# GpSimd's share of a mixer taken over by VectorE and ScalarE, and a last stage in five groups

### What does this kernel compute?

```python
def trunk_layer(x, p, conv_hist, gla_s0, lw):
    ...
    x = x + 0.5 * swiglu(rms_norm(x, n_f1), wg1, wu1, wd1)
    h = rms_norm(x, n_mix) @ w_in
    u_a, v_a, b_b, c_b, x_b, q_c, k_c, v_c, r_c, g_low = jnp.split(h, SPLIT_IDX, axis=-1)
    y_a, v_rows = gmlp_mix(u_a, v_a, w_s, b_s)                     # u * (W_s LN(v) + b)
    y_b, conv_new = short_conv(b_b, c_b, x_b, conv_hist, conv_w)   # b * conv3(c * x)
    y_c, s_new = gla_mixer(q_c, k_c, v_c, r_c, g_low, ...)         # rms_norm(o) * silu(r)
    x = x + jnp.concatenate([y_a, y_b, y_c], axis=-1) @ w_o
    x = x + 0.5 * swiglu(rms_norm(x, n_f2), wg2, wu2, wd2)
    gate = jax.nn.sigmoid(rms_norm(x, n_ple) @ w_ple_gate)
    x = x + gate * (p.astype(x.dtype) @ w_ple_proj)
    return x, conv_new, s_new, v_rows
...
    y_prompt = rms_norm(xp, final_norm)
```

### What was edited?

GpSimd no longer makes lo's or products after its masks. Its eight lo's of the mixer and output projection, and two of the last stage, go to VectorE. The products go there too: `c` is scaled once, by a square of `r` that ScalarE makes, in place of twice, and `b` is scaled in place of the convolution's result; two copies of the convolution's state go to ScalarE. The lo's of the units R and the convolution stand earlier in VectorE's list, and TensorE takes the units X[1] and R[0] earlier; three units of the second gated layer, in place of two, are begun before the first sum of squares. The last stage has five groups of 2, 2, 2, 1 and 1 tiles in place of three of 3, 3 and 2; ScalarE makes the squares and the final gains of the first four. Context lines are cut.

```diff
-    POOL_UNITS = U_R[3:] + U_B[:1] + U_U[1:] + U_WO[1:2] + U_WO[3::2] + U_FF[1:2] + U_PG[5::2]
...
-    def lo_by_pool(n):
-        return n in POOL_UNITS
     def lo_count(n):
-        return sum(lo_by_pool(m) == lo_by_pool(n) for m in range(n + 1))
+        return n + 1
...
         PROJ = [(range(0, 3), 0), (range(3, 6), 1), (range(6, 8), 2)]
-        GROUPS = [(range(0, 3), 3), (range(3, 6), 0), (range(6, 8), 6)]
+        GROUPS = [(range(0, 2), 3), (range(2, 4), 5), (range(4, 6), 0), (range(6, 7), 2), (range(7, 8), 7)]
...
-            def pool_lo(n):
-                pool.wait_ge(w_hi, n + 1)
-                pool.tensor_tensor(lo_of(n)[:], wst[n % NS][:], hi_of(n)[:].bitcast(F32), ALU.subtract
-                                   ).then_inc(w_lo_pool, 1)
             pool.wait_ge(mix_in, MIX_IN)
...
-            pool.wait_ge(r_set, 2)
-            for done, raw, scaled in ((U_Q, q_raw, q_scaled), (U_VA, va_raw, va_scaled)):
-                own_added(pool, done[-1])
-                pool.tensor_tensor(raw[:], raw[:], r_own(2), ALU.mult).then_inc(scaled, 1)
-            own_added(pool, U_C[-1])
-            pool.tensor_tensor(c_sb[:], c_sb[:], r_own(2, RH), ALU.mult).then_inc(mix_scaled, 1)
-            pool.wait_ge(mix_scaled, 1)
-            pool.tensor_tensor(c_sb[:], c_sb[:], r_own(2, RH), ALU.mult).then_inc(mix_scaled, 1)
-            own_added(pool, U_X[-1])
-            pool.wait_ge(mix_scaled, 2)
-            pool.tensor_tensor(zp[:, :, 2:2 + DEC], c_sb[:, :, dec], zx_sb[:, :, dec], ALU.mult)
-            pool.tensor_tensor(zp[:, :, DEC + 4:ZW], c_sb[:, :, own], zx_sb[:, :, own], ALU.mult)
-            first = COL["state_conv"]
-            pool.tensor_copy(zp[:, :, 0:1], cols[:, first:first + 2].unsqueeze(2))
-            pool.tensor_copy(zp[:, :, 1:2], cols[:, first + 2:first + 4].unsqueeze(2))
-            pool.tensor_tensor(zp[:, :, DEC + 3:DEC + 4], c_sb[:, :, R:R + 1], zx_sb[:, :, R:R + 1], ALU.mult)
-            pool.tensor_tensor(zp[:, :, DEC + 2:DEC + 3], c_sb[:, :, R + 1:R + 2], zx_sb[:, :, R + 1:R + 2], ALU.mult
-                               ).then_inc(zp_set, 1)
-            pool.wait_ge(gm_set, 2)
-            pool.tensor_tensor(gm[:], gm[:], r_own(2), ALU.mult).then_inc(mix_scaled, 1)
-            pool_lo(U_R[3])
-            pool.wait_ge(conv_set, 6)
-            pool.tensor_tensor(conv[:, :, 0:DEC], conv[:, :, 0:DEC], r[:, dec].unsqueeze(1).broadcast_to([P, 2, DEC]), ALU.mult)
-            pool.tensor_tensor(conv[:, :, DEC + 2:RH], conv[:, :, DEC + 2:RH],
-                               r[:, own].unsqueeze(1).broadcast_to([P, 2, OWN]), ALU.mult).then_inc(mix_scaled, 1)
-            pool_lo(U_B[0])
-            own_added(pool, U_R[-1])
-            pool.tensor_tensor(rg[:], rg[:], r_own(HEADS), ALU.mult).then_inc(rg_scaled, 1)
-            pool_lo(U_U[1])
-            pool_lo(U_WO[1])
-            own_added(pool, U_B[-1])
-            pool.wait_ge(mix_scaled, 4)
-            pool.tensor_tensor(y[:, 2:4, dec], conv[:, :, 0:DEC], b_sb[:, :, dec], ALU.mult)
-            pool.tensor_tensor(y[:, 2:4, own], conv[:, :, DEC + 2:RH], b_sb[:, :, own], ALU.mult).then_inc(yb_set, 1)
-            own_added(pool, U_U[-1])
-            pool.tensor_tensor(y[:, 0:2, :], gm[:], u_sb[:], ALU.mult).then_inc(ya_set, 1)
-            for n in U_WO[3::2] + U_FF[1:2]:
-                pool_lo(n)
-            for n in U_PG[5::2]:
-                pool_lo(n)
...
                                ).then_inc(ke_n_set, 1)
+            first = COL["state_conv"]
+            for tap in range(2):
+                act.activation(zp[:, :, tap:tap + 1], cols[:, first + 2 * tap:first + 2 * tap + 2].unsqueeze(2), ACT.Copy)
+            act.activation(r_squared[:], r[:, 0:RH], ACT.Square).then_inc(conv_ready, 1)
             split_hi(U_C[1])
...
                 act.activation(ln[0:w, i, 9:10], ln[0:w, i, 8:9], ACT.Exp, scale=-0.5).then_inc(ln_inv, 1)
-            split_hi(U_R[0])
-            split_hi(U_R[1])
+            for n in U_R:
+                split_hi(n)
+            split_hi(U_B[0])
...
             act.activation(o_sq[:], o_t[:], ACT.Square, scale=float(DV) ** -0.5).then_inc(osq_set, 1)
-            split_hi(U_R[2])
             act.wait_ge(om_full, 1)
...
                            ).then_inc(om_log, 1)
-            split_hi(U_R[3])
             act.wait_ge(om_log, 1)
             act.activation(o_r[:], o_r[:], ACT.Exp, scale=-0.5).then_inc(om_set, 1)
-            split_hi(U_B[0])
             split_hi(U_B[1])
...
             split_hi(U_PG[4])
+            def gate_sigmoid(g):
+                cs = slice(GROUPS[g][0][0], GROUPS[g][0][-1] + 1)
+                act.wait_ge(tg_set, g + 1)
+                act.activation(tg[:, cs, :], tg[:, cs, :], ACT.Sigmoid).then_inc(tg_sig, 1)
+            gate_sigmoid(0)
+            split_hi(U_PG[5])
             unit_made(act, U_PJ[1])
...
                                ).then_inc(pj_set, 1)
-            split_hi(U_PG[5])
             split_hi(U_PG[6])
-            def gate_sigmoid(g):
+            split_hi(U_PG[7])
+            def squares_and_gains(g):
                 cs = slice(GROUPS[g][0][0], GROUPS[g][0][-1] + 1)
-                act.wait_ge(tg_set, g + 1)
-                act.activation(tg[:, cs, :], tg[:, cs, :], ACT.Sigmoid).then_inc(tg_sig, 1)
-            split_hi(U_PG[7])
-            gate_sigmoid(0)
+                act.wait_ge(x4_set, g + 1)
+                act.activation(sq_own[:, cs, :], x_own[:, cs, :], ACT.Square, scale=float(D) ** -0.5).then_inc(sqo_set, 1)
+                for j in GROUPS[g][0]:
+                    act.activation(xgain[:, j, :], x_own[:, j, :], ACT.Copy, scale=col("final_norm", j)
+                                   ).then_inc(xgain_set, 1)
+            squares_and_gains(0)
             for g in range(1, len(GROUPS)):
                 gate_sigmoid(g)
+                if g < len(GROUPS) - 1:
+                    squares_and_gains(g)
             act.preload_act_table_set(LN_EXP)
...
+            def z_products():
+                own_added(dve, U_X[-1])
+                dve.wait_ge(mix_scaled, 1)
+                dve.tensor_tensor(zp[:, :, 2:2 + DEC], c_sb[:, :, dec], zx_sb[:, :, dec], ALU.mult)
+                dve.tensor_tensor(zp[:, :, DEC + 4:ZW], c_sb[:, :, own], zx_sb[:, :, own], ALU.mult)
+                dve.tensor_tensor(zp[:, :, DEC + 3:DEC + 4], c_sb[:, :, R:R + 1], zx_sb[:, :, R:R + 1], ALU.mult)
+                dve.tensor_tensor(zp[:, :, DEC + 2:DEC + 3], c_sb[:, :, R + 1:R + 2], zx_sb[:, :, R + 1:R + 2], ALU.mult
+                                  ).then_inc(zp_set, 1)
             def short_convolution():
...
+            own_added(dve, U_Q[-1])
+            dve.tensor_tensor(q_raw[:], q_raw[:], r_own(2), ALU.mult).then_inc(q_scaled, 1)
             dve.wait_ge(q_zero, 1)
...
             add_halves(U_VA[1])
+            own_added(dve, U_VA[-1])
+            dve.tensor_tensor(va_raw[:], va_raw[:], r_own(2), ALU.mult).then_inc(va_scaled, 1)
             split_lo(U_X[0])
...
                                   ALU.subtract, ALU.mult).then_inc(va_n_set, 1)
+            split_lo(U_R[0])
+            split_lo(U_R[1])
...
             add_halves(U_C[1])
-            split_lo(U_R[0])
+            split_lo(U_R[2])
             add_halves(U_X[0])
-            split_lo(U_R[1])
+            dve.wait_ge(own_sum, OWN_UNITS.index(U_C[1]) + 1)
+            dve.wait_ge(conv_ready, 1)
+            dve.tensor_tensor(c_sb[:], c_sb[:], r_squared[:].unsqueeze(1).broadcast_to([P, 2, RH]), ALU.mult
+                              ).then_inc(mix_scaled, 1)
+            split_lo(U_R[3])
             add_halves(U_X[1])
-            split_lo(U_R[2])
+            z_products()
+            split_lo(U_B[0])
+            short_convolution()
...
             add_halves(U_R[0])
-            short_convolution()
+            dve.wait_ge(gm_set, 2)
+            dve.tensor_tensor(gm[:], gm[:], r_own(2), ALU.mult).then_inc(mix_scaled, 1)
+            split_lo(U_B[1])
             add_halves(U_R[1])
...
                                          ).then_inc(o_normed, 1)
+            split_lo(U_U[0])
             add_halves(U_R[2])
-            split_lo(U_B[1])
             add_halves(U_R[3])
-            split_lo(U_U[0])
-            add_halves(U_B[0])
-            split_lo(U_WO[0])
+            own_added(dve, U_R[-1])
+            dve.tensor_tensor(rg[:], rg[:], r_own(HEADS), ALU.mult).then_inc(rg_scaled, 1)
+            split_lo(U_U[1])
             dve.wait_ge(o_normed, HEADS)
...
             y_part_share(0)
+            add_halves(U_B[0])
+            split_lo(U_WO[0])
             add_halves(U_B[1])
...
             y_part_lo(0)
+            own_added(dve, U_B[-1])
+            dve.tensor_tensor(b_sb[:], b_sb[:], r_own(2), ALU.mult).then_inc(mix_scaled, 1)
+            dve.wait_ge(conv_set, 6)
+            dve.wait_ge(mix_scaled, 3)
+            dve.tensor_tensor(y[:, 2:4, dec], conv[:, :, 0:DEC], b_sb[:, :, dec], ALU.mult)
```

(67 more changed lines are left out.)

### What did one profiled run look like?

How to read it: one execution, slowest core, us unless ns; L and a number is a source line. 1 busy time by engine, 2 the same in 40 slices (tenths; PEclk the granted TensorE clock), 3 DMA queues, 4 the chain that set the end, 5 groups by cost and what they waited for, 6 DMA issues and landing times. The chain is left out here.

```text
span 998.2 us, 13078 instructions; the slowest of 8 cores (989.0 to 998.2 us)
## 1 busy us (share of the span) xinstructions
PE 959.1 (96%) x4998; PEld 818.0 (82%) x4998; DVE 752.8 (75%) x1073; ACT 440.4 (44%) x621; POOL 45.4 (5%) x46
## 2 busy tenths in 40 slices
PE   5999999999999999999999999999999979999996
PEld 4888888888888888877787787776889878999996
DVE  3879776776777677679759768888705698999886
ACT  3844333333334333354326225355414436666653
POOL 0000000000000000000000000000002452000002
PEclk8999999999999999999999999999999969999998
DMA  8205318315315315366538218135112348999990
GB/s 226 97 16 158 116 49 236 117 42 158 116 43 158 109 50 157 100 189 208 200 105 275 85 40 244 64 109 156 40 42 87 105 158 200 292 280 269 278 273 23
DMA packets 40093, 141.51 MB, mean 142 GB/s; under 512 B 4896, under 2 KB 7904, under 8 KB 34528
## 3 DMA queue, kind: packets, MB, share of 16 engines
q1 hardware_dynamic: 39888, 140.66, 46.3%
q10 hardware_dynamic: 144, 0.03, 0.0%
HBM read 119.64 MB, written 21.03 MB: 141 GB/s over the span
## 5 line engine op out<-in xcount | busy, mean ns | idle before, releaser
L2087 PE MATMUL ps<-op_hi,wr_hi 128*128 128x512 f32 x840 | 329.6, 392 | 9.3 <-DVE wr_lo L1307 4.0
L2087 PE MATMUL ps<-op_hi,wr_lo 128*128 128x512 f32 x840 | 327.6, 390 | 0.0
L2087 PE MATMUL ps<-op_lo,wr_hi 128*128 128x512 f32 x840 | 327.5, 390 | 0.0
L2087 PEld LDWEIGHTS ps<-op_hi,wr_hi 128*128 128x128 f32 x840 | 158.0, 188 | 49.3 <-DVE x L1463 9.7
L2087 PEld LDWEIGHTS ps<-op_hi,wr_lo 128*128 128x128 f32 x840 | 158.0, 188 | 33.1
L2087 PEld LDWEIGHTS ps<-op_lo,wr_hi 128*128 128x128 f32 x840 | 158.1, 188 | 32.4
L873 ACT ACTIVATE wr_hi<-wr_raw 128x512 fp32r<-128x512 f32 (+1 forms) x124 | 76.0, 618 | 165.1 <-DVE wr_raw L1316 65.3
L2177 PE MATMUL ps<-xhl,wh 128*128 128x268 f32 (+2 forms) x336 | 87.6, 350 | 8.2 <-POOL wl L784 3.7
L1307 DVE TENSOR_TENSOR wr_lo<-wr_raw,wr_hi 128x512 fp32r<-128x512 f32 (+1 forms) x124 | 81.0, 671 | 8.6 <-ACT wr_hi L873 4.0
L1463 DVE SCALAR_TENSOR_TENSOR x<-ps,x 128x512 f32<-128x512 f32 x84 | 57.4, 687 | 37.5 <-PE ps L2087 37.5
L873 ACT ACTIVATE wr_hi<-wpair 128x512 fp32r<-128x512 f32 (+1 forms) x93 | 55.9, 613 | 57.9 <-PE ps L2087 51.2
(11 more groups left out here) (280 smaller groups left out, 1443.2 us busy)
## 6 DMA issues: line engine op xcount, KB each, us to landing
wst<-w_units SPq DMA_DIRECT2D x100, 512.0 KB, 5.2
h_ops<-hq SPq DMA_DIRECT2D x11, 1792.0 KB, 8.7
op_raw<-h_ops SPq DMA_DIRECT2D x14, 1024.0 KB, 8.6
wpair<-w_up SPq DMA_DIRECT2D x11, 1024.0 KB, 5.8
wpair<-w_gate SPq DMA_DIRECT2D x10, 1024.0 KB, 11.3
wpair<-w_down SPq DMA_DIRECT2D x8, 1024.0 KB, 6.7
op_raw<-h_ops SPq DMA_DIRECT2D x7, 768.0 KB, 6.1
x<-x_slots SPq DMA_DIRECT2D x5, 1024.0 KB, 15.7
```

The lines of the kernel that those rows point to most:

```text
L2087: last = pe.matmul(out, w_[idx][:, m, :], x_[:, n, :], start=idx in (0, 1, 3) and m == 0 and w_ is wr_hi and x_ is xh_, stop=m == npair - ...
```

### What were the times without the change?

| | before |
|---|---|
| median of 3 executions | 1000.55 us (999.55 to 1000.58) |
| the profiled execution | 1000.39 us, span of its slowest core 998.2 us |
| spans of all cores | 989.0 to 998.2 us |
| busy, share of the span: TensorE / weight loads | 96% / 82% |
| VectorE / ScalarE / GpSimd | 75% / 44% / 5% |

### What was expected?

TensorE was taken to pace the kernel nearly everywhere, but VectorE to bound 790 to 840 us. The projection ending 10 us sooner and about 3 us saved at the end led to 987.5 us, range 982 to 995.

### What happened to the run time?

Change in run time: -1.1%.

| | before | after |
|---|---|---|
| median of 4 executions | 1000.23 us | 989.70 us (988.19 to 989.85) |
| ratio | | 0.9894, 95% interval 0.9879 to 0.9909 |
| span of the slowest core in the profile | 998.2 us | 986.4 us |
| busy: VectorE / GpSimd | 752.8 / 45.4 us | 745.5 / 3.7 us |

The kernel is 10.5 us faster.

What follows compares the result with a forecast made beforehand.

Steps and rivals of the forecast that it cites:

- VectorE's slow instructions were GpSimd's doing: Between 790 and 840 us, instructions slow beside GpSimd, such as 1,009 ns against 376 ns, should lose their excess without it.
- some 16 us of hold-ups: VectorE's excesses expected to go: about 2.5 us at L1925, 1.9 at L1755, 4.4 at L1966, 2.1 at L1559, 5 elsewhere.
- 5 us "elsewhere": Excess on VectorE outside the four named source lines, put at another 5 us by estimate.
- What VectorE took over: Over eight lo's of 1.2 us and a few us of products, 13 us; three lo's and the convolution before 790 us.
- the last y part would be ready about 9 us sooner: In the VectorE-bound stretch of 790 to 840 us, the last y part is ready about 9 us sooner.
- the output projection would end 10 us sooner: Output projection ends 10 us sooner; TensorE, full at clock 1.00 afterwards, keeps the gain.
- DMA might give some of it back: After the projection, DMA, busy 0.94, may give back some of the gain; no size given.
- the last stage would gain about 3 us: At the end, VectorE's chain of three groups from 981.26 us: a one-tile last group and ScalarE's squares save about 3 us.
- The way to the other side: Slow VectorE instructions are not GpSimd's doing; 13 us of moved work lands on VectorE, about 1,006 us; slower given 0.07.

### Why was the prediction right, and where its sizes were off?

The main cause of the 10.5 us: in the kernel before, VectorE's instructions with two inputs in SBUF (and two with one, the convolution's first taps) stood still while GpSimd read SBUF, on the engine that bounded the mixer and the output projection. That stretch, from VectorE's first sum of a Q unit to ScalarE's first squares of the second gated layer, took 82.2 us. With GpSimd's work taken away and the old order kept for the units X[1], R and B[0] and the convolution, it took 75.3 us; with the new order it is 73.1. With eight idle subtractions put on GpSimd, for which nobody waits, it rose to 84.5 us and the kernel was slower than before (ratio 1.0020, 95% 1.0001 to 1.0039); with memsets in their place it stayed at 73.1. How the 6.9 us between 82.2 and 75.3 divide is not shown: TensorE had also waited 3.7 us, in two waits, for lo's that GpSimd itself made, and no run takes these waits away alone. The idle subtractions show that hold-ups are enough for a loss of that size, as TensorE waits for none of them.

- That VectorE's slow instructions were GpSimd's doing, and that taking over its work would still pay: right. The prediction counted some 16 us of hold-ups. The same instructions, compared between the two traces, give 17.9 us: by shape 4.4 in the eight splits of the projection's results, 3.7 in eleven lo's, 2.5 in the products with the norm's gain, 2.3 in the convolution's first taps, 2.2 and 2.1 in the first y part's product and its sharing out, 0.7 in the lo's of two y parts. Its 5 us "elsewhere", an estimate without rows, are the taps, the y product, the y lo's and 1.6 of the lo's: 6.8 us. What VectorE took over was mis-sized too, 13 us in the prediction: eight lo's of 1.2 us and 5.3 us of products are 15.1 us in the trace after. So VectorE regains only somewhat more by not waiting than it pays for the work.

- What a hold-up is was not in the prediction. The Trainium skill, page "SBUF — State Buffer", section "Who interferes with whom", says that a VectorE instruction with two SBUF inputs contends with a GpSimd instruction that reads SBUF, not with one that only writes; its section "Summary: rules for kernel authors" says that the second of the two to issue is blocked until the first finishes. The runs agree on each point: 2.33 us for a product of two numbers a partition beside a subtraction, 353 ns for the splits (354 without it) beside memsets, and a GpSimd subtraction of 3.39 in place of 2.37 us where VectorE was first. The page also says that instructions of VectorE with one input contend in their two-port modes. The convolution's first taps, 562 against 301 ns beside memsets, fit that, but no run here shows the mode.

- That the last y part would be ready about 9 us sooner: mis-sized. From VectorE's first sum of a Q unit to the end of that part's lo it took 63.9 us before and 56.3 after (820.82 less 756.90, and 812.91 less 756.64), 7.6 less. The heavier moved work may be one reason. The trace after shows a second place: VectorE, with its list ahead of the others, waited 2.77 us for a hi that ScalarE wrote late, behind two instructions of mixer C's norm. No run takes either away, so their shares are not shown.

ScalarE's and VectorE's timelines of the kernel after, at that point:

```profile
789.47 0.79 ACT L1143 ACTIVATE o_r<-ps,eps 128x640 f32<-128x640 f32 x1 [2.75 <-PE ps L2330]
790.29 0.74 ACT L1146 ACTIVATE o_r<-o_r 128x640 f32<-128x640 f32 x1
790.93 1.99 ACT L913 ACTIVATE xhl<-wst 128x1024 fp32r<-128x1024 f32 x2
```

```profile
788.76 0.48 DVE L1901 TENSOR_TENSOR gm<-gm,r 128x320 f32<-128x320 f32 x1
792.01 1.22 DVE L1517 TENSOR_TENSOR xhl<-wst,xhl 128x1024 fp32r<-128x1024 f32 x1 [2.77 <-ACT xhl L913]
```

- That the output projection would end 10 us sooner and TensorE would keep that: nearly. ScalarE's first squares of the second gated layer came 9.1 us sooner, its second ones, at the end of that layer, 8.3 (9.1 less 0.8). At the first ones TensorE was the later engine after the change: its own sums of squares began at 833.60 us, when ScalarE's squares had started at 830.12; before, these were 840.73 and 839.14. It now begins three units of that layer ahead of them in place of two; whether the 0.8 us come from there is not shown. In the projection TensorE ran at a granted clock of 0.73 between 810 and 820 us, between its two levels (1.2 and 2.4 GHz), after a stretch in which it had been busy for 6.30 of 10 us; before the change it was worse, 0.50 there, after 7.05 of 10 us. How much of the gain is the clock's, no run separates.

- That DMA might give some of it back: not seen. Between 840 and 950 us of the trace after, TensorE was full, 110 of 110 us, at a DMA share of 0.92.

- That the last stage would gain about 3 us by a one-tile last group and ScalarE's squares: it gained 2.4, in part by another way. The prediction read that TensorE had finished about a microsecond before the last group was reduced; in the trace before its last gate product ended at 987.01 us, 2.2 us before that reduction (989.20). With the three groups of before and GpSimd's two lo's, in a kernel otherwise as after, the stage took 32.9 us; with the same groups and no GpSimd 31.9; with five groups and ScalarE's squares and gains 30.2. So, of these 2.7 us, the groups and squares are worth 1.7 and GpSimd's two lo's 1.0 by holding VectorE up, which the prediction had named (the product of 1.75 us) but not counted by itself.

- The way to the other side, slow instructions that are not GpSimd's doing and 1,006 us, did not come about. The new order, which could have been another cause, is worth 2.2 us where GpSimd is idle, as far as it was put back.

Together the prediction had 987.5 us where 989.7 was measured: a gain of 12.7 us was forecast and 10.5 came, with the mixer's gain over by 1.7 us (10 against 8.3) and the last stage's by 0.6. That the sum came this near is in part luck: the hold-ups and the moved work were each put some 2 us too low, and these two errors cancel.

### What carries over to other kernels?

Where VectorE bounds a stretch, look for the same instruction on the same shape at two durations, and at what GpSimd reads at those times: the wait is inside the busy time and no releaser is named. One GpSimd subtraction cost VectorE up to 2.2 us here, more than the 1.2 us of doing it itself. What only writes, as a memset, cost the kernel nothing here; it lengthened only two one-input instructions, by 0.26 us each. A last stage can be worth cutting so that its last group is one tile and so that squares and gains of the earlier groups lie on another engine: the two together gave 1.7 us here.

### What was not expected of the hardware?

The hold-up does not grow with VectorE's instruction: a product of two numbers a partition took 2.33 us, and by its duration it would count among VectorE's heavy work; alone it takes 0.16. Eight GpSimd subtractions, 22.1 us in all with their own waits, held VectorE up for 15.1 us and made the kernel 12.6 us slower than the changed kernel without them (by the ratios to the kernel before, 1.0020 less 0.9894, of 1000 us), more than the whole change had gained.
